# Second feed-forward block: gate and up tiles split in two parts and streamed past the tokens, with twelve raw slots

## What was changed

Gate and up tiles of the second feed-forward block are split like those of the first. The split tokens `xhl` become the stationary operand, and gate and up of one block stream past them together as 256 columns, so that their output has the tokens on the partitions. The product silu(gate) * up is therefore turned by a TensorE transpose (`turn_hidden`), and ScalarE copies it back (`turned`) before the down product, which stays f32 on raw tiles. The boundary ahead of the block now splits the normed tokens, and the first four tiles are split before the block begins. The raw slots are 12 in place of 16; the slot of a split tile is free once it is split.

```diff
-RAW = 2 * RING
+RAW = RING + 4
+N_FFN1 = SEQ.index(("gate1", 0))
...
+        in_two = [n < N_SPLIT or k in ("gate1", "up1") for n, (k, t) in enumerate(SEQ)]
+        pair_of = [n for n in range(NC_TILES) if in_two[n]]
...
         def c_hi_tile(n):
-            return woh[:, EARLY[n], :] if n in EARLY else cwh[:, n % WBUF, :]
+            return woh[:, EARLY[n], :] if n in EARLY else cwh[:, pair_no(n) % WBUF, :]
...
-        NEXT = {0: KT}
+        NEXT = {0: KT, 2: N_FFN1}
...
                 elif n >= N_SPLIT + RAW:
-                    sp.wait_ge(cw_used, n - RAW + 1)
+                    if in_two[n - RAW]:
+                        wait_split(sp, n - RAW)
+                    else:
+                        sp.wait_ge(cw_used, n - RAW + 1)
...
+            def turn_hidden(f):
+
+                pe.wait_ge(up_r, FT + f + 1)
+                if f >= 2:
+                    pe.wait_ge(turn_r, NHP + f - 1)
+                pe.transpose(banks(2 + f % 2)[:, 0:OWN], hid[:, f % 2, 0:OWN], ident).then_inc(turn_f, 1)
+
+            def by_tokens(f):
+
+                nonlocal n_c
+                for k in range(2):
+                    wait_split(pe, n_c + k)
+                if f >= 2:
+                    pe.wait_ge(up_r, FT + f - 1)
+                elif f == 0:
+                    pe.wait_ge(y_out, 3 * KT)
+                at = pair_no(n_c) % WBUF
+                o, two = banks(f % 2)[:, 0:NA], slice(at, at + 2)
+                for kt in range(KT):
+                    if f == 0:
+                        wait_n(2, kt)
+                    if f >= 1 and kt == KT // 2:
+                        turn_hidden(f - 1)
+                    x_hi, x_lo, cols = xhl[:, kt, 0, OWN:NA], xhl[:, kt, 1, OWN:NA], slice(kt * P, kt * P + P)
+                    mm(o, x_hi, cwh[:, two, cols], kt == 0, False)
+                    mm(o, x_lo, cwh[:, two, cols], False, False)
+                    ins = mm(o, x_hi, cwl[:, two, cols], False, kt == KT - 1)
+                ins.then_inc(cw_used, 2)
+                n_c += 2
...
                 for f in range(FT + 1):
-                    if f < FT:
+                    if L == 1 and f < FT:
+                        by_tokens(f)
+                    elif L == 1:
+                        turn_hidden(f - 1)
+                    elif f < FT:
...
-                            pe.wait_ge(up_r, FT + f)
+                            pe.wait_ge(turn_r, NHP + f)
...
-                                ins = whole(o, n_c, m, hid[:, b, 0:OWN], f == 1 and m % 2 == 0)
+                                ins = whole(o, n_c, m, hid[:, b, OWN:NA], f == 1 and m % 2 == 0)
...
                 if i in NEXT:
                     c_round(NEXT[i] + 3)
-                for kt in range(KT) if i < 2 else ():
+                for kt in range(KT):
                     act.wait_ge(n_ready, KT * i + kt + 1)
                     act.activation(xhl[:, kt, 0, lo:hi], xn[:, kt, lo:hi], ACT.Copy).then_inc(nhi_ready, 1)
...
+            def turned(f):
+
+                act.wait_ge(turn_f, NHP + f + 1)
+                act.activation(hid[:, f % 2, OWN:NA], banks(2 + f % 2)[:, 0:OWN], ACT.Copy).then_inc(turn_r, 1)
...
+            c_round(N_FFN1)
+            c_round(N_FFN1 + 1)
...
+            c_lo(N_FFN1)
+            c_lo(N_FFN1 + 1)
             for t in range(KT):
                 dve.wait_ge(cw_used, n + 1)
                 o = banks(t % 4)
                 dve.tensor_scalar(y[:, t, OWN:NA], o[:, 0:OWN], par_col(BO + t), None, ALU.add).then_inc(y_out, 1)
                 n += 1
             boundary(2)
+            c_lo(n + 2)
+            c_lo(n + 3)
             ffn(1)
```

More of the change, by code:

```diff
@@ L163, in build_program @@
         s_k.close()
+        s_x = ExitStack()
+        craw = keep(s_x, "craw", [P, RAW - RING, T])
+        s_x.close()
         lor = keep(ctx, "lor", [P, T])
@@ L238, in build_program @@
         s_c = ExitStack()
-        s_x = ExitStack()
-        craw = keep(s_x, "craw", [P, RAW - RING, T])
-        s_x.close()
         cwh = keep(s_c, "cwh", [P, WBUF, T], F32R)
@@ L275, in build_program @@
         SP_K, SP_V = range(2)
-        pr_in, c_in, l2_in, rst_in, bank_full = sem("params_loaded"), sem("const_loaded"), sem("loras_loaded"), sem("rst_then_raw15_loaded"), sem("sum_bank_full")
+        pr_in, c_in, l2_in, rst_in, bank_full = sem("params_loaded"), sem("const_loaded"), sem("loras_loaded"), sem("rst_loaded"), sem("sum_bank_full")
         x_own, x_rest = sem("x_own_loaded"), [sem(f"x_rest{i}_then_raw{RING + i}_loaded") for i in range(4)]
@@ L291, in build_program @@
         b_ready = sem("ka1_ready")
-        k_in, sw_in, sa_in = sem("k_then_raw12_loaded"), sem("decay_then_raw13_loaded"), sem("rate_then_raw14_loaded")
+        k_in, sw_in, sa_in = sem("k_loaded"), sem("decay_loaded"), sem("rate_loaded")
         v_in = [sem("v_loaded0"), sem("v_loaded1")]
@@ L313, in build_program @@
         yv_r, ya_r = sem("y_step_by_vector"), sem("y_step_by_scalar")
-        cw_in = [sem(f"ring{i}_loaded") for i in range(RING)] + x_rest + [k_in, sw_in, sa_in, rst_in]
+        cw_in = [sem(f"ring{i}_loaded") for i in range(RING)] + x_rest
         cw_hi, cw_lo, cw_lo_p, cw_used = sem("cw_hi_ready"), sem("cw_lo_ready"), sem("cw_lo_pool_ready"), sem("cw_tile_used")
@@ L323, in build_program @@
         rot_f, rope_r, kcopy_r, vt_r = sem("rotated_full"), sem("rope_done"), sem("keys_copied"), sem("values_turned")
+        turn_f, turn_r = yt_f, yt_r
         s_f, o_f, pt_f, sm_m, nm_r, p_r, pt_r, oz_r, raw_r, den_r, qraw_r = wf[0], uf[1], uf[0], wr[0], wr[1], xc[0], xc[1], xr[0], xr[1], xt[0], xt[1]
@@ L524, in wait_prep, with pair_no @@
                 eng.wait_ge(bon_r, r // 2 + 1)
-        pool_splits = [k == "down0" for k, t in SEQ]
+        pool_splits = [k in ("down0",) for k, t in SEQ]
+        in_two = [n < N_SPLIT or k in ("gate1", "up1") for n, (k, t) in enumerate(SEQ)]
+        pair_of = [n for n in range(NC_TILES) if in_two[n]]
+        def pair_no(n):
+            return sum(in_two[:n])
         WO_BEFORE_TURN = 40
@@ L534, in c_hi_tile @@
         def c_hi_tile(n):
-            return woh[:, EARLY[n], :] if n in EARLY else cwh[:, n % WBUF, :]
+            return woh[:, EARLY[n], :] if n in EARLY else cwh[:, pair_no(n) % WBUF, :]
         def c_lo_tile(n):
-            return wo_lo[EARLY[n]] if n in EARLY else cwl[:, n % WBUF, :]
-        NEXT = {0: KT}
+            return wo_lo[EARLY[n]] if n in EARLY else cwl[:, pair_no(n) % WBUF, :]
+        NEXT = {0: KT, 2: N_FFN1}
         FIRST_SPLIT = {0: KT, 1: SEQ.index(("qkv", 8)) + WBUF - 1}
@@ L555, in wait_raw_tile @@
             s = raw_slot(n)
-            before = -(-(N_SPLIT - s) // RING) if s < RING else (1, 1, 1, 1, NHP, NHP, NHP, 1)[s - RING]
+            before = -(-(N_SPLIT - s) // RING) if s < RING else 1
             eng.wait_ge(cw_in[s], 16 * (before + (n - N_SPLIT) // RAW + 1))
@@ L570, in wait_split, with wait_load, loaded_tile @@
             else:
-                eng.wait_ge(cw_lo, n + 1 - sum(pool_splits[:n + 1]))
+                eng.wait_ge(cw_lo, pair_no(n + 1) - sum(pool_splits[:n + 1]))
+        def wait_load(eng, n):
+            if n < N_SPLIT:
+                eng.wait_ge(cw_in[n % RING], 16 * (n // RING + 1))
+            else:
+                wait_raw_tile(eng, n)
+        def loaded_tile(n):
+            return ring[:, n % RING, :] if n < N_SPLIT else raw_tile(n)
         def cols_c(i):
@@ L726, in boundary @@
                     pool.tensor_tensor(x[:, m:m + 2, lo:hi], x[:, m:m + 2, lo:hi], y[:, m:m + 2, lo:hi], ALU.add).then_inc(res_pool, 2)
-                if i >= 2:
+                if i == 3:
                     return
@@ L736, in splits @@
                     if pool_splits[n] and SEQ[n][0] == part:
-                        pool.wait_ge(cw_hi, n + 1)
-                        pool.tensor_tensor(c_lo_tile(n), ring[:, n % RING, :], c_hi_tile(n).bitcast(F32), ALU.subtract).then_inc(cw_lo_p, 1)
+                        pool.wait_ge(cw_hi, pair_no(n) + 1)
+                        pool.tensor_tensor(c_lo_tile(n), loaded_tile(n), c_hi_tile(n).bitcast(F32), ALU.subtract).then_inc(cw_lo_p, 1)
             boundary(0)
@@ L1183, in wait_weights @@
             def wait_weights(n):
-                if n < N_SPLIT:
+                if in_two[n]:
                     wait_split(pe, n)
@@ L1227, in ffn @@
                             if f >= 2:
-                                pe.wait_ge(up_r, FT * L + f - 1)
-                            elif L == 0:
+                                pe.wait_ge(up_r, f - 1)
+                            else:
                                 pe.wait_ge(y_out, KT)
-                            else:
-                                pe.wait_ge(y_out, 3 * KT)
                             for kt in range(KT):
                                 if f == 0 and up == 0:
[L1235 to L1242, removed]
+                                    wait_n(i, kt)
```

(30 more changed lines are left out.)

## What the kernel has to compute

```python
def swiglu_ffn(x, w_gate_up, w_down):
    h = x @ w_gate_up
    gate, up = h[..., :D_FF], h[..., D_FF:]
    return (jax.nn.silu(gate) * up) @ w_down

for i in range(DEPTH):
    h = rmsnorm(x, norm_g[i, 0])
    ...                                   # i = 0: time mix, i = 1: attention
    x = x + rmsnorm(h, norm_g[i, 1])
    h = swiglu_ffn(rmsnorm(x, norm_g[i, 2]), ffn_w_gate_up[i], ffn_w_down[i])
    x = x + rmsnorm(h, norm_g[i, 3])
```

## Where the time went without the edit

| | before |
|---|---|
| median of 3 runs | 1162.39 us (1162.23 to 1166.57) |
| profiled execution: time, span | 1164.91 us, 1163.1 us (core 5) |
| spans of the eight cores | 1149.6 to 1163.1 us |
| granted clock of the eight cores, mean | 0.948 to 0.961 |
| PE busy | 1012.2 us (87%) |
| DVE, ACT, POOL busy | 594.3, 499.0, 284.6 us |
| HBM read | 121.97 MB |

### Profiler output for the unedited kernel

The page is one execution under the profiler, slowest core; times in us unless marked ns, Lnnn a source line. Parts: engine busy times, 40 slices in busy tenths (PEclk is TensorE's granted clock), DMA queues, the critical chain, the costliest instruction groups (busy, mean ns, idle before and its releaser), DMA issues.

```text
span 1163.1 us, 33385 instructions; the slowest of 8 cores (1149.6 to 1163.1 us)
## 1 busy us (share of the span) xinstructions
PE 1012.2 (87%) x14700; PEld 876.5 (75%) x14700; DVE 594.3 (51%) x951; ACT 499.0 (43%) x970; POOL 284.6 (24%) x293
## 2 busy tenths in 40 slices
PE   3999999998667887878877759899999989799997
PEld 2847777876556666666666649799999979599997
DVE  3691214032567776877776551866566574430002
ACT  3234335222366676767665630544444441520001
POOL 0000111022335444545454230323223320200000
PEclk9999999999689999999898968999999999899999
DMA  8422443520421202112114041266665625459980
GB/s 244 140 73 99 172 155 137 163 80 39 99 43 36 72 20 64 49 31 76 41 39 156 4 146 53 81 191 182 181 186 178 181 92 161 166 176 290 296 253 19
DMA packets 45039, 141.42 MB, mean 122 GB/s; under 512 B 4768, under 2 KB 6944, under 8 KB 44896
## 3 DMA queue, kind: packets, MB, share of 16 engines
q1 hardware_dynamic: 39360, 119.29, 34.2%
q0 software_dynamic: 5392, 19.89, 4.3%
q10 hardware_dynamic: 144, 0.11, 0.0%
HBM read 121.97 MB, written 17.30 MB: 120 GB/s over the span
## 4 chain that ended last, share of the span: by engine, by line
PE 67%; issue 13%; DVE 7%; POOL 6%; ACT 6%; DMA 1%; DVEq 0%; POOLq 0%; ACTq 0%
PE ps L754 64%; POOL SP L703 3%; PE ps L915 2%; DMA h<-xT 1%; DVE Wc L1910 1%; POOL XT L697 1%; POOL Kc L693 1%; DVE y L2044 1%; ACT XT L1507 1%; POOL T L672 1%; DVE xn L2065 1%; ACT XT L1510 1%; DVE X L1906 1%; DVE T L1958 1%; ACT T L1571 0%
## 5 line engine op out<-in xcount | busy, mean ns | idle before, releaser
L754 PE MATMUL ps<-xhl,cwh 128*128 128x256 f32 x768 | 141.7, 285 | 2.6 <-POOL xhl L731 1.4
L754 PEld LDWEIGHTS ps<-xhl,cwh 128*128 128x128 f32 x768 | 119.9, 192 | 5.0 <-DVE xhl L2062 2.4
L1610 ACT ACTIVATE cwh<-ring 128x1024 fp32r<-128x1024 f32 x74 | 78.3, 1058 | 104.8 <-PE ps L754 104.6
L754 PE MATMUL ps<-xhl,cwl 128*128 128x256 f32 x384 | 108.6, 283 | 0.0
L703 POOL TENSOR_SCALAR SP<-S,pend 128x64 f32<-128x64 f32 x112 | 61.4, 548 | 119.6 <-DVE S L1923 101.1
L2007 DVE TENSOR_TENSOR cwl<-ring,cwh 128x1024 fp32r<-128x1024 f32 x52 | 64.1, 1234 | 41.4 <-ACT cwh L1610 38.5
L738 POOL TENSOR_TENSOR cwl<-ring,cwh 128x1024 fp32r<-128x1024 f32 x22 | 53.0, 2407 | 127.0 <-ACT cwh L1610 127.0
L1771 DVE TENSOR_TENSOR wl<-wst,wh 128x1024 fp32r<-128x1024 f32 x16 | 21.7, 1359 | 117.8 <-ACT wh L1393 114.9
L754 PE MATMUL ps<-xh,wh 128*128 128x512 f32 x256 | 81.4, 399 | 0.0
L754 PE MATMUL ps<-xl,wh 128*128 128x512 f32 x256 | 79.0, 390 | 0.0
L754 PE MATMUL ps<-xh,wl 128*128 128x512 f32 x256 | 78.9, 389 | 0.0
(11 more groups left out here) (256 smaller groups left out, 2358.0 us busy)
## 6 DMA issues: line engine op xcount, KB each, us to landing
ring<-wt SPq DMA_DIRECT2D x120, 512.0 KB, 4.7
craw<-wt SPq DMA_DIRECT2D x40, 512.0 KB, 5.5
wst<-wt SPq DMA_DIRECT2D x26, 512.0 KB, 3.8
kv_scratch<-ost POOLq DMA_DIRECT2D x16, 512.0 KB, 3.1
wa_scratch<-ost POOLq DMA_DIRECT2D x16, 512.0 KB, 2.9
T<-wa_scratch SPq DMA_DIRECT2D x16, 256.0 KB, 5.3
vin<-kv_scratch SPq DMA_DIRECT2D x16, 256.0 KB, 3.1
T_b<-wa_scratch SPq DMA_DIRECT2D x16, 256.0 KB, 3.8
```

The source lines that it names most:

```text
L754: return pe.matmul(o, a, b, start=start, stop=stop, skip_group_check=True)
L1610: act.activation(c_hi_tile(n), ring[:, n % RING, :], ACT.Copy).then_inc(cw_hi, 1)
```

## Measured

Run time went down by 0.94%.

| | before | after |
|---|---|---|
| median of 8 runs | 1162.95 us (1159.80 to 1166.79) | 1152.89 us (1148.11 to 1200.14) |
| ratio after to before | | 0.9906, 95% interval 0.9880 to 0.9933 |
| profiled execution: time, span | 1164.91 us, 1163.1 us (core 5) | 1156.95 us, 1155.2 us (core 4) |
| PE busy | 1012.2 us | 1007.1 us |
| DVE, ACT busy | 594.3, 499.0 us | 648.7, 548.7 us |

The change makes the kernel 0.9% faster, about 10 us. The highest run of after is a disturbed execution; the ratio leaves it out.

What follows compares the result with a forecast made beforehand. The prediction took TensorE to bound the kernel where the change acts. Saving 12 us over 22 blocks, less 2.5 us at the boundary and 1 us at the end, gave 8.5 us less: 1154 us, 8 times in 10 between 1148 and 1162.

Steps and rivals of the forecast that it cites:

- main cause: Second feed-forward block, TensorE: gate and up become 24 products of 256 columns from split tiles, 119 ns apiece, 2.86 us.
- the edges: Boundary before the second feed-forward block and end of the kernel: estimated 2.5 us and 1 us given back, 3.5 us together.
- What bounded the stage: Second feed-forward block: TensorE bounds it, busy 100.00 of 100.00 us without a wait, 5.35 us a block.
- The saving: Second feed-forward block: about 4.8 us a block after the change, 0.55 us less each, 12 us over 22.
- What is given back at the boundary: Before the second feed-forward block: token and tile splits on VectorE and conversions on ScalarE lengthen the chain, 2.5 us.
- What is given back at the end: End of the second feed-forward block: the last down tile waits for transpose and copy, 1 us.
- Splits in steady state: Second feed-forward block: the splits fit, 2.1 us on ScalarE and 2.5 us on VectorE per 4.8 us.
- Transfers: Second feed-forward weight tiles: 328 GB/s needed against 280 to 316 there; twelve slots and early freeing should cover it.
- The feared case: Second feed-forward block: transfers hold at about 290 GB/s without lead, a block takes 5.4 us plus the edges, 1168 us.
- The sum: Whole kernel: 12 us saved over the blocks minus 3.5 us given back, 8.5 us less, 1154 us.

## Afterwards

### Why the prediction was right

The prediction was 1154 us, between 1148 and 1162, most likely faster; measured were 1152.89 us against 1162.95. Its main cause held: gate and up of the second feed-forward block became cheaper on TensorE, which bounded the stage, 0.59 us a block. Its terms were off in size: the block saved 1.0 us more in all than it said, and the edges cost 1.7 us less. Both errors point the same way, so they did not cancel.

**What bounded the stage.** It said that TensorE did, without a gap, at 5.35 us a block of f32 records. That was so. With gate and up streamed past the tokens but left in f32, at 128 columns to a product, the kernel took 1166.93 us, 1.0025 times the kernel before, so the new order, the shared bank and the slots gained nothing. (f32 with 256 columns was not run; the estimate for it, from f32 records of 256 columns 0.216 us apart, is 0.1 us a block.)

**The main cause.** Sixteen f32 products of 128 columns, two records of 0.111 us each (3.56 us a block), became 24 fp32r products of 256 columns at 0.119 us (2.86 us), and they pay for a turn of 0.105 us besides. The measured block went from 5.36 to 4.77 us. Both halves of the change are needed: with the tiles split but the weights still stationary, and so 128 columns to a product, the 48 products cost 0.111 us each, and the kernel took 1201.69 us, 3.0% over the kernel before. The prediction took the 256-column price, 0.119 us, from the first feed-forward block, where the weights are stationary, and was right to do so, but did not say that the width was the condition of the gain.

The Trainium skill, page "FP8 and Floating Point Precision", section "TensorE Precision Notes", counts four passes for true FP32; the trace agrees, 128 columns in 0.223 us being about four times 128 cycles at 2.4 GHz, an estimate of 0.213 us. The Trainium skill, page "TensorE: Matmul & The Clock Gate", section "Back-to-back issue gap", says that in a stream of load and product pairs both set the spacing, and gives about 81 ns for 128 columns. Here the spacing for 128 fp32r columns is 111 ns, and the measurement decides.

**The saving.** It said 0.55 us a block and 12 us over 22. Measured are 0.59 us in mid-stage, and 110.8 against 99.1 us from the first to the last block, 11.7 us over 21 intervals. The whole stage, from the attention's first score product to the first store, fell from 171.6 to 160.4 us, 11.2 us.

**What is given back at the boundary.** It said 2.5 us; this term was mis-sized. From the first score product to the first block's hidden rows it is 53.0 to 53.6 us before and 53.3 to 53.6 us after, so hardly anything is lost up to there except what block 0 did not gain, 0.6 us: it is paced by the split tokens, and from its first product to its hidden rows it took 4.06 us, against 3.77 before. Block 1 followed after 3.78 us, with a wait of 0.6 us for the second pair of tiles in it, where it had been 3.57 and should have become 0.6 us less: 0.8 us given back. The prediction added the split of the tokens to the chain, but TensorE was occupied meanwhile: the eight f32 products that keep its clock up (sixteen records) took 3.6 us from 1035.90 us, the norm's factor was ready at 1036.8, and the first product on the split tokens started at 1039.17, 3.27 us after the first of these records. Before the change that distance was 3.45 us.

**What is given back at the end.** It said 1 us; from the last block's hidden rows to the first store it is 7.6 us before and 8.0 after, 0.4 us more. The wait for the turned rows was 0.5 us.

**Splits in steady state.** It said that they fit. They do: 2.0 us of ScalarE and 2.4 us of VectorE in each block's 4.77 us, ready 2.7 us ahead, with no wait of TensorE between block 1 and the last turn.

**Transfers.** It said that they get tighter and that twelve slots filled ahead cover the difference. They do, with nothing to spare: from 1055 to 1130 us the changed kernel's DMA engines were busy 0.99 of the time at 328 GB/s, while TensorE had no gap. With one of the three products left out, 21 us less for TensorE, the kernel took 1142.40 us and the stage fell by 7 to 9 us only: blocks took 3.80 us up to about the eighth, and 4.73 to 4.88 us on average from there on, the DMA engines busy all the time at 325 to 328 GB/s and ScalarE waiting 29.6 us for tiles. So once the tiles loaded ahead are used up, transfers set about the pace that the changed kernel has, 4.77 us a block: less work on TensorE gains only what those tiles give, 7 to 9 us here. The Trainium skill, page "HBM Reference", section "Specifications (TRN2)", gives a core about 358 GB/s when both cores of a pair stream; the runs agree in that the rate over 50 and 75 us stayed below it, at 325 to 328; single slices of 4.9 us reached 386 and 411. The feared case, 1168 us with transfers at 290 GB/s, did not occur: they gave 328 GB/s when more was asked. With eight slots in place of twelve the one run took 1169.91 us and the stage was 9 to 11 us longer, 8 us of it ahead of the block: the first split, which stands before the evictions of the output projection, waited 4.8 us for its tile and held ScalarE, VectorE and then TensorE.

**The sum.** It said 12 - 3.5 = 8.5 us. The stage gave 22 x 0.59 = 13.0 us less 1.8 (0.6 in block 0, 0.8 at block 1, 0.4 at the end), 11.2 us: 1.0 us more came from the blocks, 1.7 us less went at the edges. Between the medians of the whole kernel it is 10.1 us; the time of the slowest core also holds what the cores scatter ahead of the stage, 13 us in the profiled run before and 20 us in that after.

### What to carry to other kernels

Before f32 products are replaced by split fp32r ones, count columns: three products are cheaper than one f32 product only if each streams about 256 columns, for at 128 and 64 columns a product still costs 0.11 us, and one f32 product of 128 columns 0.22. Where the tokens are few, make them the stationary operand, let two weight tiles stream as one, and pay one turn. Before more work is taken from TensorE, look at the DMA engines' busy share: it was 0.99 here, and of 21 us less on TensorE only the 7 to 9 us that tiles loaded ahead allowed were gained. An engine's extra work at a boundary costs nothing while TensorE still runs filler there, but a preparation put early in an in-order engine is safe only if its data has certainly landed.

### What the runs showed of the hardware

- A load with its fp32r product took 0.111 us for 64 and for 128 columns and 0.119 us for 256, at a granted clock of 1.00. An f32 record took 0.111 us for 128 columns, and those of the clock-keeping f32 products of 256 columns came 0.216 us apart (16 starts in 3.24 us), two to a product. So f32 grows with its columns here, and fp32r hardly does up to 256.
- With 64 columns to a product the granted clock fell from 1.00 to 0.50, the 1.2 GHz level, though TensorE was busy 20.00 of every 20 us. It had run the same number of loads and products as with 128 columns, which kept 1.00. That was one run, on another chip than the others. There the kernel before ran cores 0 to 3 at a mean granted clock of 0.95 to 0.96 and cores 4 to 7 at 0.83 to 0.84, and this one ran all eight at 0.85 to 0.88. Whether the narrow products alone bring the clock down was not settled.
- The DMA engines moved 325 to 328 GB/s per core at a busy share of 0.99 to 1.01 over 50 us, on all eight cores at once, and 328 GB/s over 75 us in the changed kernel.
